# A hybrid encoder layer on eight cores: four raw weight slots and four split slots in place of six and three

## What was changed

Two constants change: the number of raw slots, from 6 to 4, and the number of slots for the split halves, from 3 to 4 (each holds a high half and a remainder). The memory that the weights take stays the same, twelve slots of 4 KB in each partition.

```diff
 SPLIT_TILES = list(SPLIT)
 CROSSED = [n for n, (kind, i) in enumerate(TILES) if kind == "ff1" or kind == "ff2" and i % 4 == 3]
-NRAW, NPART, NX = 6, 3, 8
+NRAW, NPART, NX = 4, 4, 8
```

## The computation

```python
proj = rms_norm(x, norm_mix_g) @ w_in
q, k, v, gu, gv, z, xbc, dt_raw, gates = split(proj)
y_a = window_attention(q, k, v, ...)          # |i - j| <= 128
y_b = spatial_gating(gu, gv, ...)             # chunks of 128 positions
y_c = ssd_branch(z, xbc, dt_raw, ...)         # forward and backward scans over the sequence
gt = sigmoid(gates)
merged = gt[0] * (y_a @ w_up_attn) + gt[1] * (y_b @ w_up_gmlp) + gt[2] * (y_c @ w_up_ssd)
h = x + merged @ w_out
out = h + square(relu(rms_norm(h, norm_ff_g) @ w_ff1)) @ w_ff2
```

## The kernel as it stood

| | before |
|---|---|
| median of 3 runs | 545.08 us (543.52 to 545.11) |
| the profiled execution | 543.02 us, span 541.5 us on its slowest core (539.2 to 541.5) |
| PE / PEld busy | 527.2 (97%) / 503.4 us (93%) |
| DVE / ACT / POOL busy | 315.7 (58%) / 248.7 (46%) / 62.1 us (11%) |
| HBM read | 90.85 MB, 173 GB/s with the writes |
| chain that ended last | PE 89%, DVE 4%, DMA 2%, issue 2%, ACT 2% |

### One profiled run, no edit

The page is one execution under the profiler, slowest core; times in us unless marked ns, Lnnn a source line. Parts: engine busy times, 40 slices in busy tenths (PEclk is TensorE's granted clock), DMA queues, the critical chain, the costliest instruction groups (busy, mean ns, idle before and its releaser), DMA issues.

```text
span 541.5 us, 10649 instructions; the slowest of 8 cores (539.2 to 541.5 us)
## 1 busy us (share of the span) xinstructions
PE 527.2 (97%) x3670; PEld 503.4 (93%) x3670; DVE 315.7 (58%) x556; ACT 248.7 (46%) x440; POOL 62.1 (11%) x78
## 2 busy tenths in 40 slices
PE   6999998999999999999999999999999999999996
PEld 4879988999999999988979988999999999999996
DVE  3876676435644215668847124633369888766663
ACT  4965325322323136551917470410257777645541
POOL 0001000000000000000000012410144555400000
PEclk9999998999999999999999999999999999999999
DMA  8960112118004527787644953468778777777770
GB/s 200 291 236 1 40 45 76 41 40 134 22 2 132 181 77 226 169 255 229 223 140 152 237 209 120 153 205 278 236 246 273 248 244 240 248 253 236 248 216 15
DMA packets 28801, 92.32 MB, mean 170 GB/s; under 512 B 4259, under 2 KB 7651, under 8 KB 28364
## 3 DMA queue, kind: packets, MB, share of 16 engines
q1 hardware_dynamic: 27756, 87.22, 51.6%
q10 hardware_dynamic: 992, 4.41, 3.9%
HBM read 90.85 MB, written 2.86 MB: 173 GB/s over the span
## 4 chain that ended last, share of the span: by engine, by line
PE 89%; DVE 4%; DMA 2%; issue 2%; ACT 2%; SPq 1%; ACTq 0%; DVEq 0%
PE ps L369 29%; PE ps L380 18%; PE ps L382 7%; PE ps L373 7%; PE ps L374 7%; PE ps L375 7%; PE ps L436 4%; DMA stage<-in_x_T 2%; PE ps L563 1%; PE ps L537 1%; PE ps L583 1%; PE ps L420 1%; PE ps L578 1%; PE ps L549 1%; PE ps L605 1%
## 5 line engine op out<-in xcount | busy, mean ns | idle before, releaser
L1093 DVE TENSOR_TENSOR w_lo<-w_raw,w_hi 128x1024 fp32r<-128x1024 f32 x78 | 95.4, 1223 | 31.2 <-ACT w_hi L797 31.0
L797 ACT ACTIVATE w_hi<-w_raw 128x1024 fp32r<-128x1024 f32 x78 | 82.1, 1054 | 51.3 <-PE ps L375 27.1
L369 PE MATMUL ps<-xo,w_raw 128*128 128x172 f32 (+1 forms) x672 | 104.0, 311 | 0.0
L369 PEld LDWEIGHTS ps<-xo,w_raw 128*128 128x128 f32 x672 | 98.8, 189 | 5.5 <-issue 5.3
L380 PE MATMUL ps<-hg,w_hi 128*128 128x344 f32 x256 | 69.7, 355 | 0.2 <-DVE ff_t L1305 0.2
L380 PE MATMUL ps<-hidden,w_hi 128*128 128x344 f32 x256 | 69.2, 353 | 0.0
L382 PE MATMUL ps<-hg,w_lo 128*128 128x172 f32 x256 | 61.9, 242 | 0.0
L382 PE MATMUL ps<-hidden,w_lo 128*128 128x172 f32 x256 | 61.9, 242 | 0.0
L373 PE MATMUL ps<-xh,w_hi 128*128 128x428 f32 (+1 forms) x128 | 46.4, 363 | 5.2 <-DVE xr L1156 2.7
L373 PE MATMUL ps<-xr,w_hi 128*128 128x300 f32 x160 | 48.5, 303 | 1.3 <-DVE xr L1156 1.3
L382 PEld LDWEIGHTS ps<-hg,w_lo 128*128 128x128 f32 x256 | 49.0, 191 | 0.0
(11 more groups left out here) (252 smaller groups left out, 816.4 us busy)
## 6 DMA issues: line engine op xcount, KB each, us to landing
w_raw<-in_w_tiles SPq DMA_DIRECT2D x144, 512.0 KB, 4.7
decay<-s_ac_rows ACTq DMA_DIRECT2D x4, 516.0 KB, 7.0
s_bias_rows<-s_bias_row ACTq DMA_DIRECT2D x1, 2048.0 KB, 16.1
stage<-in_x_T SPq DMA_DIRECT2D x3, 514.0 KB, 10.5
xin_more<-in_x_T SPq DMA_DIRECT2D x3, 514.0 KB, 13.7
grown<-s_ac_pairs SPq DMA_DIRECT2D x2, 688.0 KB, 12.0
w_mix_sb<-in_w_mix SPq DMA_DIRECT2D x1, 1032.0 KB, 10.3
bias<-s_bias_rows SPq DMA_DIRECT2D x1, 1026.0 KB, 8.4
```

The costliest lines, as they stand in the source:

```text
L369: return pe.matmul(out, w_raw[:, n % NRAW, k], x, start=first, stop=last)
L797: act.activation(w_hi[:, m % NPART], w_raw[:, n % NRAW], ACT.Identity).then_inc(w_high, 1)
L1093: dve.tensor_tensor(w_lo[:, s], w_raw[:, n % NRAW], w_hi[:, s].bitcast(F32), ALU.subtract).then_inc(w_low, 1)
```

## Expected

TensorE was taken to bound the kernel, busy 527 of 541.5 us. Terms of 2 (grown), 2 (c tiles), 3 (split tiles) and 1.5 us (bias, feed-forward) gave 8.5, taken as 7.5: 552.5 us, range 546.5 to 561.

## Timing with the edit

The edit cost 2.4% of the run time.

| | before | after |
|---|---|---|
| median | 544.32 us (4 runs, 543.52 to 545.11) | 557.26 us (4 runs, 556.78 to 558.22) |
| ratio | | 1.0236, 95% interval 1.0216 to 1.0256 |
| spans by core | 539.2 to 541.5, mean 540.3 us | 547.3 to 556.7, mean 551.9 us |

What follows compares the result with a forecast made beforehand.

Steps and rivals of the forecast that it cites:

- TensorE bounds the kernel, so a late load is lost time: Whole kernel: TensorE is busy 527 of 541.5 us with no wait for a weight tile, so a delayed matmul is lost time.
- The fourth split slot gives next to nothing: Split halves: a free slot three tiles earlier mostly goes unused, and the passes of 1.05 and 1.22 us already end in time.
- Losses lie at single sites beside other transfers, not everywhere: Weight loads: ordinary ones still arrive; those beside another transfer or ahead of a split do not always; 8.5 us in all.
- The way to the other side: Fewer loads in flight land nearer 3.9 us, ScalarE's waits go: 544.5 us; chances within 0.3% 0.09, faster 0.03.
- Grown: Weight load behind the transfer of grown (12.0 us), issued two tiles later: 2 us lost.
- The prediction's lead of 7.1 us: Plain weight tiles, 2.35 us each: the lead of a load falls from five tiles, 11.8 us, to three, 7.1 us.
- The c tiles: First c tiles end together, so two refills and x_res (8.4 us) start at once with two tiles of cover: 2 us lost.
- The step to the split tiles: Plain tiles giving way to split ones, above all first ff1: 7.0 us against 7.1 of lead, h and hg late: 3 us.
- The part of the term for k and v: At k and v plain tiles give way to split ones; part of the 3 us term, with no size of its own.
- Bias and the feed-forward part: Bias, and single late loads in the feed-forward part: 1.5 us lost.
- a slot's round of 7.6 us: Feed-forward part: 4.7, 1.05, 1.22 us and hand-overs make a slot's round, against four tiles of some 2.15 us.
- The sum: All sites taken singly: 8.5 us, taken as 7.5 because some overlaps or is made up by idle engines; forecast 552.5 us.

## Looking back

### Why the time rose, and where the prediction was short

**The main cause.** The cut from six raw slots to four takes the lead of a plain load from five tiles to three, 7.1 us, and that is less than a load takes when it meets another large transfer. With this cut alone, three split slots kept, the ratio to before was 1.0236, that of the full change; with five raw slots and three split slots it was 1.0016. The largest part is lost in the eight c tiles, where x_res (688 KB, the input that is added back) is loaded: 6.7 us in the mean and 2.0 to 9.7 by core, out of a mean of 11.6. With seven eighths of x_res left out these tiles lost 0.15 us, and the kernel took 551.6 us. The first two c tiles are multiplied as a pair, so no slot comes free for 4.6 us; the DMA engines run dry (share 0.02 for 3 us on the slowest core), and then two refills and x_res start together. The refill behind x_res landed after 11.8 us there. Issuing x_res one load earlier, so that it moves while the pair is multiplied, brought those tiles' loss down to 2.1 us and the median from 557.3 to 552.2 (551.5 to 556.8).

**What held.** *TensorE bounds the kernel, so a late load is lost time:* its waits for weight loads went from none to 7.8 us on the slowest core (core 5 in what follows), and nothing was made up later. *The fourth split slot gives next to nothing:* with four raw slots and three split slots the ratio was the same. *Losses lie at single sites beside other transfers, not everywhere:* the median landing stayed at 4.7 us, and three cores lost 0.01 us at most in all of the 166.6 us from the first u to the first c tile (bias, k, v and grown are in that stretch), in which ordinary loads are used by the dozen. *The way to the other side (fewer loads in flight, each landing sooner, and ScalarE no longer waiting for finished tiles):* both signs showed. The median landing of the loads issued between 350 and 400 us fell on every core, from 4.6 to 5.6 us by core to 4.4 to 4.9, and ScalarE's waits for TensorE ahead of its splits fell from 48.8 to 3.3 us. Neither helped the loads behind a large transfer.

**Grown (two transfers of 688 KB), 2 us expected:** 1.9 in the mean, so the term fits the mean core; two cores lost 6.1 and 6.8, and the metric is the slowest core. The prediction's lead of 7.1 us is not the one there: other matmuls stand between the tiles, and on core 5 the load behind grown was wanted 11.7 us after its issue and landed after 14.2. Of the 6.1 us 2.8 were the wait; the rest was mostly TensorE at its lower clock, with 4.92 us for a tile of 2.54.

**The c tiles, 2 us expected:** this is the step that failed, in its size; they lost 6.7. It named the right place and reason (two refills and x_res at once, little cover), but priced the burst with a landing from the kernel before, 8.4 us for x_res. Before, x_res was issued ahead of the pair, with few loads beside it, and the load behind it landed in 6.7 to 9.2 us by core. In the burst x_res took 7.0 to 12.1 us, and the load behind it 7.5 to 12.7. The cover was wrong the other way: not two tiles but three, less the time of issuing, some 6 us. TensorE then waited 1.7 to 6.6 us in these tiles.

**A term left out: the clock.** After a wait TensorE came back slow. On core 5 it stood still from 376 to 381 us and the granted clock then read 0.50, its level of 1.2 GHz; on the core with a wait of 6.5 us the three c tiles that followed took 10.21 us, on a core with 1.7 us of wait 7.24. So 3.0 us came on top of 6.5; in the mean the waits are 4.6 of the 6.7 us. The Trainium skill ("TensorE: Matmul & The Clock Gate", "HAM oscillation — how this bites in real kernels") tells of matmuls that restart at the low rate after a wait for data; the trace agrees.

**The step to the split tiles, 3 us expected:** 1.9, and 0.2 with five raw slots. The first ff1 tile's load comes late, and ScalarE, which has its split ahead of the previous out tile's `hg` in program order, holds that up as well; ScalarE and then VectorE in after:

```profile
407.59 1.06 ACT L797 ACTIVATE w_hi<-w_raw 128x1024 fp32r<-128x1024 f32 x1 [4.47 <-DMA w_raw<-in_w_tiles]
408.55 0.42 ACT L1070 ACTIVATE hg<-h,norm_g_sb 128x172 fp32r<-128x172 f32 x1
```

```profile
409.08 0.40 DVE L1343 SCALAR_TENSOR_TENSOR hg<-h,norm_g_sb,hg 128x172 fp32r<-128x172 f32 x1 [4.40 <-ACT hg L1070]
409.39 1.22 DVE L1093 TENSOR_TENSOR w_lo<-w_raw,w_hi 128x1024 fp32r<-128x1024 f32 x1
410.53 0.33 DVE L1341 TENSOR_TENSOR h<-ps,x_res 128x172 f32<-128x172 f32 x1
```

The first ff1 matmul starts at 411.12, behind that last row. It is argued from this chain and was not tried alone. The part of the term for k and v was empty: they lie in the stretch in which three cores lost 0.01 us.

**Bias and the feed-forward part, 1.5 us expected:** bias nothing, by the same three cores. The feed-forward part lost 0.9, but not by single late loads: 0.6 of it is lost in the first two ff1 tiles, the end of the same step (on core 5 1.5 of 1.6 us, with a granted clock of 0.57 from 412 to 416 us). That a slot's round of 7.6 us fits under four tiles of 2.15 each held.

**The sum** came to 8.5 and was cut to 7.5 for overlap. No overlap was there: TensorE is the path, so losses at different times add up. They were 11.4 us in the mean, and the metric takes the slowest core, which gathers more. The median of 557.3 us, 12.9 over before, lies above the forecast of 552.5 and inside the range of 546.5 to 561; that the range held owes something to the k, v, bias and feed-forward terms, which came out too large while the c tiles came out too small.

### What to carry to other kernels

The number of prefetch slots is not judged by the median landing of a load but by its landing at the worst place: list the large transfers and the spots where several tiles end together, and compare the lead with the landing of a load behind them. The step is sharp: four tiles of lead cost 0.2% here (0.3% at most, by its interval) and three cost 2.4%. Where a short lead can't be helped, put the large transfer where the slots free nothing, and price a starved TensorE above its wait, as it comes back at its lower clock.

### What the runs showed of the hardware

- Moving x_res to a second queue made the load behind it land in 8.5 us in place of 11.8 and x_res in 15.2 in place of 11.3 (core 5): the queues share the engines, and each pays for the other. With grown on the second queue it was the load issued ahead of it that took 11.8 to 13.3 us on five cores, where it had taken 5.2 to 8.3.
- A load lands with the last of the 16 DMA engines. On core 0 four weight loads issued behind x_res landed at 377.5, 378.8, 380.0 and 381.3 us, while the mean share of the engines was 0.30 from 375 to 377 us and 0.07 and 0.06 in the four after, about one engine's.
- After standing still from 376 to 381 us TensorE on core 5 was granted 0.50 from 382 to 384, 0.75 to 386 and 1.00 from 386 us on, which made the next three tiles 1.7 us longer (8.91 against 7.24 us).
- The same program lost nothing on three cores and 6.1 and 6.8 us on two others at one transfer, with grown landing in 9.4 us (median of its two halves) on core 0 and 12.4 on core 5, and the load behind it in 10.4 and 14.2.
